# One-hots without GpSimd in a routing stage, and routing operations spread between the dots and sums of an expert stage

## The diff under test

- Routing stage: GpSimd's multiplication is gone. VectorE writes the one-hots of the second key half in one operation of 4 x 128 columns, and those of the first half in four operations of 128 columns, each of which compares and multiplies by the weight at once, with both scalars read from a column of `picksT`. The ring of one-hots has 5 places instead of 3. A tile's picks are transposed and copied at the start of the slot, ahead of the next queries.
- Expert stage: the class `Router`, which the routing stage has already, replaces `OldRouter`. Its operations are a generator; one step (for the keys, one operation of each half) is taken after each dot from the fourth on, the rest behind the dots. A sample head's route is taken in steps between the V sums. The weights of the next unit come after the fifth V sum, a sample head's after the second dot of the next unit. A tile's last two steps come between the dots of the next unit, and ScalarE's exponentials ahead of other GELUs.

```diff
-        AB = s.sb("AB", [P, 3, 2, BATCH, KEYS])
+        AB = s.sb("AB", [P, HOTS, 2, BATCH, KEYS])
...
-                        if b >= 3:
-                            dve.wait_ge(g_summed, b - 2)
+                        if b >= HOTS:
+                            dve.wait_ge(g_summed, b - HOTS + 1)
                         cells = slice(b % BATCHES * BATCH, (b % BATCHES + 1) * BATCH)
-                        dve.tensor_tensor(AB[:, b % 3, :, :, :],
-                                          iota[:, :].unsqueeze(1).unsqueeze(1).broadcast_to([P, 2, BATCH, KEYS]),
-                                          picksT[:, 0:2, cells].unsqueeze(3).broadcast_to([P, 2, BATCH, KEYS]),
-                                          ALU.is_equal).then_inc(hot_ready, 1)
+                        dve.tensor_tensor(AB[:, b % HOTS, 1, :, :],
+                                          iota[:, :].unsqueeze(1).broadcast_to([P, BATCH, KEYS]),
+                                          picksT[:, 1, cells].unsqueeze(2).broadcast_to([P, BATCH, KEYS]),
+                                          ALU.is_equal)
+                        for c in range(BATCH):
+                            cell = b % BATCHES * BATCH + c
+                            last = dve.tensor_scalar(AB[:, b % HOTS, 0, c, :], iota[:, :], picksT[:, 0, cell:cell + 1],
+                                                     picksT[:, 2, cell:cell + 1], ALU.is_equal, ALU.mult)
+                        last.then_inc(hot_ready, 1)
...
-            @block.gpsimd
-            def _(pool):
-                for b in range(DENSE * BATCHES):
-                    pool.wait_ge(hot_ready, b + 1)
-                    pool.wait_ge(pT_ready, b // BATCHES + 1)
-                    cells = slice(b % BATCHES * BATCH, (b % BATCHES + 1) * BATCH)
-                    pool.tensor_tensor(AB[:, b % 3, 0, :, :], AB[:, b % 3, 0, :, :],
-                                       picksT[:, 2, cells].unsqueeze(2).broadcast_to([P, BATCH, KEYS]),
-                                       ALU.mult).then_inc(A_ready, 1)
...
-                        pe.wait_ge(A_ready, b + 1)
+                        pe.wait_ge(hot_ready, b + 1)
...
-        r_ = OldRouter(s)
+        r_ = Router(s, s.sb("iota", [P, TOP]))
...
                 for U in range(ALL):
                     ahead = [n for n in range(PART * (U + 1), PART * (U + 2)) if n < EXPERT_TILES]
+                    if U % 4 == 3 and U < UNITS:
+                        exps(route_at["sample", U // 4])
                     for n in ahead[0:2]:
                         gelus(n)
-                    act.wait_ge(dots_ready, U + 1)
+                    act.wait_ge(u_used, (U + 1) * TOP)
                     act.activation(act_d[:, :], dots[:, :], ACT.Gelu).then_inc(gelu_ready, 1)
-                    for n in ahead[2:3]:
-                        gelus(n)
                     if U + 1 < UNITS:
                         exps(route_at["unit", U + 1])
-                    for n in ahead[3:]:
+                    for n in ahead[2:]:
                         gelus(n)
...
+                def route(c, to, ready):
+
                     dve.wait_ge(sc_in[c % SC], 16 * (c // SC + 1))
-                    r_.keys(dve, ch, sc[:, c % SC, :, :])
+                    halves = [r_.top16(dve, ch, None, sc[:, c % SC, half, :], r_.top[:, c % 2, half, :], r_.pos[:, c % 2, half, :])
+                              for half in range(2)]
+                    for _, n in zip(*halves):
+                        yield
+                    ch.need(n)
                     dve.sem_inc(keys_done, 1)
-
-                def route_pairs(to, ready):
-                    r_.sums(dve, ch).then_inc(best_ready, 1)
-                    r_.places(dve, ch, sel[:, :, :])
-                    dve.scalar_tensor_tensor(out=to, in0=sel[:, 0, :], scalar=float(KEYS), in1=sel[:, 1, :],
+                    yield from r_.pairs(dve, ch, c, best_ready)
+                    dve.scalar_tensor_tensor(out=to, in0=r_.sel[:, 0, :], scalar=float(KEYS), in1=r_.sel[:, 1, :],
                                              op0=ALU.mult, op1=ALU.add).then_inc(ready, 1)
...
                 for U in range(ALL):
                     tile = U // HEADS if U < UNITS else TILES_G
                     steps = dense(U) if U < UNITS else iter(())
+                    picks = route(route_at["unit", U + 1], idx[1 - U % 2][:, :], idx_ready) if U + 1 < UNITS else iter(())
                     dve.wait_ge(h_in[tile % 2], 16 * (tile // 2 + 1))
                     for k in range(TOP):
                         dve.wait_ge(landed[k], U * 32 + 16)
                         dve.tensor_tensor_reduce(ring[:, k, :], ring[:, k, :], h[:, tile % 2, :], 1.0, 0.0,
                                                  ALU.mult, ALU.add, dots[:, k:k + 1]).then_inc(u_used, 1)
-                        if k in (3, 7, 11, 15):
+                        if k in (3, 7, 11):
                             next(steps, None)
-                    dve.wait_ge(u_used, U * TOP + TOP)
-                    dve.sem_inc(dots_ready, 1)
-                    if U + 1 < UNITS:
-                        route_keys(route_at["unit", U + 1])
+                        if k == 1 and sample is not None:
+                            route_weights(route_at["sample", sample], samples_head(sample)[1])
+                            sample = None
+                        if k >= 3:
+                            next(picks, None)
+                        if k >= 5:
+                            next(end, None)
+                    next(picks, None)
+                    next(steps, None)
+                    for _ in picks:
+                        pass
                     dve.wait_ge(gelu_ready, U + 1)
...
                     ch.link(dve.tensor_tensor(coef[:, :], act_d[:, :], weights, ALU.mult))
-                    if U + 1 < UNITS:
-                        route_pairs(idx[1 - U % 2][:, :], idx_ready)
...
                     next(steps, None)
+                    if U < UNITS and U % 4 == 2:
+                        sample = U // 4
+                        picks = route(route_at["sample", sample], samples_head(sample)[0], smp_ready)
                     for k in range(TOP):
                         add_v(U, k)
                         if k in (3, 8, 12):
                             next(steps, None)
+                        if k == 4 and U + 1 < UNITS:
+                            route_weights(route_at["unit", U + 1], w[1 - U % 2][:, :])
+                        next(picks, None)
...
-                    if U + 1 < UNITS:
-                        route_weights(route_at["unit", U + 1], w[1 - U % 2][:, :])
-                    if U < UNITS and U % 4 == 2:
-                        c = route_at["sample", U // 4]
-                        to_idx, to_w = samples_head(U // 4)
-                        route_keys(c)
-                        route_pairs(to_idx, smp_ready)
-                        route_weights(c, to_w)
                     if U < UNITS and U % HEADS == HEADS - 1:
                         total(U)
-                        finish(tile, P, G2p[:, :])
+                        dve.sem_inc(acc_ready, 1)
+                        end = finish(tile, P, G2p[:, :])
```

More of the change, by code:

```diff
@@ L1981 @@
 BATCHES = P // BATCH
+HOTS = 5
 HALF = P // 2
 H_BATCHES = HALF // BATCH
[L1986 to L2053, removed]
@@ L2173, in peer_routes @@
         (consts_in, wq_in, wq_rest_in, turned, hT_ready, q_summed, q_ready, s_summed, s_ready, keys_done, best_ready,
-         ex_ready, picked, p_turned, pT_ready, hot_ready, A_ready, g_summed, g_read, own) = (s.sem(n) for n in (
+         ex_ready, picked, p_turned, pT_ready, hot_ready, g_summed, g_read, own) = (s.sem(n) for n in (
              "consts_in wq_in wq_rest_in turned hT_ready q_summed q_ready s_summed s_ready keys_done best_ready "
-             "ex_ready picked p_turned pT_ready hot_ready A_ready g_summed g_read own").split())
+             "ex_ready picked p_turned pT_ready hot_ready g_summed g_read own").split())
         g_stored = [s.sem(f"g_stored{n}") for n in range(2)]
@@ L2197, in batches @@
             return range((DENSE - 1) * BATCHES, DENSE * BATCHES)
+        first_slots = [r for r in range(ROUTES + 2) for b in batches(r) if b % BATCHES == 0]
+        assert len(first_slots) == DENSE and all(b % BATCHES == 0 for r in first_slots for b in batches(r)[:1])
         def turn_slot(k):
@@ L2300, in _ @@
                 for r in range(ROUTES + 2):
+                    if r in first_slots:
+                        act.wait_ge(p_turned, first_slots.index(r) + 1)
+                        act.copy(picksT[:, :, :].rearrange("p a n -> p (a n)"), t_b[:, 0:3 * P]).then_inc(pT_ready, 1)
                     if r + 1 < ROUTES:
@@ L2308, in _ @@
                     for b in batches(r):
[L2309 to L2312, removed]
                         half = b // H_BATCHES
@@ L2427, in _ @@
                 for r in range(ROUTES + 2):
+                    if r in first_slots:
```

(60 more changed lines are left out.)

## The computation

```python
q = (xt @ lp['peer_wq']).reshape(M, PEER_HEADS, 2, PEER_QHALF)
s = jnp.einsum('mhpd,hpnd->mhpn', q, lp['peer_keys'])
s1, i1 = lax.top_k(s[:, :, 0], PEER_TOPK)
s2, i2 = lax.top_k(s[:, :, 1], PEER_TOPK)
cand = (s1[..., :, None] + s2[..., None, :]).reshape(M, PEER_HEADS, PEER_TOPK * PEER_TOPK)
cidx = (i1[..., :, None] * PEER_NKEYS + i2[..., None, :]).reshape(M, PEER_HEADS, PEER_TOPK * PEER_TOPK)
top, j = lax.top_k(cand, PEER_TOPK)
idx = jnp.take_along_axis(cidx, j, axis=-1).reshape(M, PEER_HEADS * PEER_TOPK)
wts = jax.nn.softmax(top, axis=-1).reshape(M, PEER_HEADS * PEER_TOPK)
...
u = jnp.take(pu, ii, axis=0)
act = jax.nn.gelu(jnp.einsum('md,mkd->mk', xx, u), approximate=False)
vv = jnp.take(pv, ii, axis=0)
return jnp.einsum('mk,mkd->md', (act * ww).astype(xx.dtype), vv)
```

## The kernel as it stood

| | before |
|---|---|
| time, median of 3 runs | 4925.6 us (4917.78 to 4930.88) |
| the profiled execution: its time, its span | 4924.38 us, 4922.6 us |
| busy: TensorE, VectorE | 4320.8 us (88%), 3258.4 us (66%) |
| busy: ScalarE, GpSimd | 1123.4 us (23%), 1691.8 us (34%) |
| DMA moved | 1012.28 MB, mean 206 GB/s |
| granted TensorE clock, mean | 0.934 |
| G's batches in the routing stage (first one-hot to last) | 2428.1 to 2895.1 us |

### Profiler output for the unedited kernel

One profiled execution on the slowest core, in us unless ns is written; L12 is line 12 of the kernel. 1 busy time (PEld: TensorE's weight loads), 2 busy tenths in 40 slices (PEclk: granted clock), 3 DMA queues, 4 the chain that ended last, 5 costly groups with the idle time before them and its releaser, 6 DMA issues. The chain is left out here.

```text
span 4922.6 us, 80274 instructions
## 1 busy us (share of the span) xinstructions
PE 4320.8 (88%) x30920; PEld 2969.4 (60%) x30920; DVE 3258.4 (66%) x6400; ACT 1123.4 (23%) x2257; POOL 1691.8 (34%) x1412
## 2 busy tenths in 40 slices
PE   6999999985888888996988769999999999989980
PEld 5999998664777776653977744444444444434430
DVE  4232332545666662112897758999999999999998
ACT  2000000434555552124233331101111101111101
POOL 0000000001212220000143356675767576666766
PEclk9999999667999999998999889999999999999995
DMA  5422224211211103114023169999999999999998
GB/s 200 172 105 95 93 89 140 94 59 57 79 40 31 31 26 133 70 52 160 28 85 88 47 211 395 373 406 367 393 388 388 355 406 372 408 352 403 378 348 307
DMA packets 350538, 1012.28 MB, mean 206 GB/s; under 512 B 39084, under 2 KB 122988, under 8 KB 344696
## 3 DMA queue, kind: packets, MB, share of 16 engines
q0 software_dynamic: 156672, 570.49, 29.9%
q1 hardware_dynamic: 193528, 437.24, 24.5%
HBM read 903.69 MB, written 103.92 MB: 205 GB/s over the span
## 5 line engine op out<-in xcount | busy, mean ns | idle before, releaser
L2808 PE MATMUL peer_s_b<-dense_hT_d,peer_ut 128*128 128x512 f32 x2048 | 901.5, 593 | 24.9 <-DMA peer_ut<-in_peer_ut 24.9
L2591 POOL DMA_INDIRECT peer_ring<-in_peer_v,peer_idx x544 | 742.6, 1365 | 289.1 <-issue 160.7
L2585 POOL DMA_INDIRECT peer_ring<-in_peer_u,peer_idx x544 | 580.6, 1067 | 386.6 <-DVE peer_acc L2708 165.1
L2808 PEld LDWEIGHTS peer_s_b<-dense_hT_d,peer_ut 128*128 128x128 f32 x2048 | 389.9, 190 | 515.8 <-issue 490.7
L1568 POOL TENSOR_TENSOR rw_An<-rw_abT,rwc_rw_join 128x256 f32<-128x256 f32 x160 | 134.5, 847 | 1620.0 <-DVE rw_abT L1481 1284.5
L2708 DVE SCALAR_TENSOR_TENSOR peer_acc<-peer_ring,peer_coef,peer_acc 128x1024 f32<-128x1024 f32 x534 | 654.3, 1285 | 0.0
L2747 DVE CUSTOM_DVE_ANT_0 peer_ring<-peer_ring,peer_h 128x1024 f32<-128x1024 f32 x544 | 633.7, 1220 | 2.4 <-DVE peer_h L2724 1.0
L2818 PE MATMUL peer_held<-peer_vt,peer_mix 128*128 128x512 f32 x1024 | 480.0, 613 | 71.4 <-DVE peer_mix L2658 71.4
L57 PE MATMUL proj_acc<-proj_hT_high,proj_w_low 128*128 128x352 f32 x1584 | 514.8, 325 | 16.2 <-DVEq L403 16.2
L58 PE MATMUL proj_acc<-proj_hT_low,proj_w_high 128*128 128x352 f32 x1584 | 509.6, 322 | 0.0
L59 PE MATMUL proj_acc<-proj_hT_high,proj_w_high 128*128 128x352 f32 x1584 | 509.0, 321 | 0.0
(11 more groups left out here) (436 smaller groups left out, 6848.4 us busy)
## 6 DMA issues: line engine op xcount, KB each, us to landing
peer_ut<-in_peer_ut SPq DMA_DIRECT2D x128, 512.0 KB, 9.5
peer_vt<-in_peer_v SPq DMA_DIRECT2D x128, 512.0 KB, 11.1
pT<-proj_o SPq DMA_DIRECT2D x66, 528.0 KB, 3.0
front_w<-in_w_in SPq DMA_DIRECT2D x66, 512.0 KB, 4.0
G<-route_G SPq DMA_DIRECT2D x32, 1024.0 KB, 9.3
peer_gt<-G SPq DMA_DIRECT2D x64, 512.0 KB, 7.5
ahead_room<-in_w_ada SPq DMA_DIRECT2D x16, 1024.0 KB, 6.4
peer_ring<-in_peer_u,peer_idx POOLq DMA_INDIRECT x544, 11.2
```

What stands on the lines that cost most here:

```text
L2585: pool.indirect_dma_start(out=ring[:, k, :], out_offset=None, in_=t["peer_u"], in_offset=bass.IndirectOffsetOnAxis(ap=idx[U % 2][:, k:k + ...
L2591: pool.indirect_dma_start(out=ring[:, k, :], out_offset=None, in_=t["peer_v"], in_offset=bass.IndirectOffsetOnAxis(ap=idx[U % 2][:, k:k + ...
L2808: last = pe.matmul(s_b[:, n % 2, :], ut[:, n % UT, k, :], hT_d[:, k, :], start=(k == 0), stop=(k == KD - 1))
```

## Expected

The prediction took VectorE's path, with its gaps between dependent routing operations, as the expert stage's bound, TensorE next; GpSimd's link added to routing batches. 4,925.6 - 85 - 60 = 4,780 us, 8 times in 10 between 4,715 and 4,845.

## Measured

The edit saved 3.1% of the run time.

| | before | after |
|---|---|---|
| time, median of 4 runs | 4928.24 us (4917.78 to 4933.86) | 4773.93 us (4771.9 to 4777.95) |
| span of the profiled execution | 4922.6 us | 4776.2 us |
| first query product, routing stage | 2327.3 us | 2331.0 us |
| first expert score on TensorE | 2924.3 us | 2884.9 us |
| last held sum with V on TensorE starts | 4787.3 us | 4643.6 us |

The ratio is 0.969, with a 95% interval of 0.9672 to 0.9708: 154 us faster in the medians, 146 in the two profiled executions. A held sum with V is one that stays in PSUM to the end of the stage; the very last sum with V starts a little later, at 4792.1 and 4651.6 us.

A forecast was written before the change was run, and what follows sets the result against it.

The forecast's parts named there:

- 85 us in the expert stage: Expert stage: gain taken from spreading routes and moving a tile's last steps, limited by TensorE; 85 us.
- 60 in the routing stage: Routing stage: gain taken over 128 one-hot batches and cheaper weight scaling, with TensorE's queries as next limit; 60 us.
- The two main causes named: Expert stage: VectorE's gaps between dependent routing operations, 85 us; routing stage: GpSimd's link in each one-hot batch, 60 us.
- a saving of 3.4 to 4 us per route: Expert stage: each of 40 routes, spread between dots and V sums, shortens VectorE's path, 135 to 160 us in all.
- some 15 us: Expert stage: moving a tile's last steps takes some 15 us more off VectorE's path, beyond the routes.
- TensorE as the next limit: Expert stage: TensorE's idle 4.3% allows 80 us, and a clock of 1.00 instead of 0.98 perhaps 20 more.
- three resources are nearly full at once: Expert stage, per 500 us: VectorE busy 468, TensorE 478, DMA at share 0.99 moving 385 GB/s.
- the batch 1.35: Routing stage: VectorE's one-hot batch, half the comparison (about 0.75) plus four 128-wide operations at 0.15 each, about 1.35 us.
- the way to slower: Routing stage: narrow operations cost 0.9 us each, 350 us over 128 batches, expert stage gaining nothing; some 5,275 us; slower 0.03.

## Review

### Why the prediction was right

The forecast was 4,780 us, from 85 us in the expert stage and 60 in the routing stage; measured were 4773.93 us, with 104 and 43 us in the traces. The two main causes named were the right ones, but that the sum came within 6 us is partly luck: 19 us too few in the one stage and 17 too many in the other nearly cancel.

- **The main cause of the gain is that VectorE no longer stands still between routing operations that depend on each other.** A route is the chain of small VectorE operations that picks the experts of 128 tokens and one head; its first ten operations (the keys) take the 16 best of each of two halves. The forecast took a saving of 3.4 to 4 us per route from comparing a route in one piece (11.2 us) with two interleaved ones (7.8 us). The mechanism holds; what a route saves is bounded only from below, because TensorE caps the gain. With each route in one piece again and every other part of the change kept, the kernel took 4880.1 us instead of 4773.93, and the expert stage 1,865.9 us as against 1,863.1 before the change and 1,758.7 after it. With only the ten key operations of each route reordered, so that the two halves take turns, it took 4806.14 us: the keys shrank from 4.79 to 2.68 us and 74 us came back, with nothing spread. The trace shows why: a 0.29 us maximum is followed by the search that needs it only after 0.44 us, while two independent maxima take 0.47 us together. The last 32 us came with spreading the operations between dots and V sums. How much of them is the same cause was not separated, for the dots' waits for gathered rows fell as well, from 19.5 to 2.3 us.

The Trainium skill's page "VectorE: DVE Perf Modes", section "The DRAIN you can't avoid", says that the next operation does not start until the pipeline is empty, and that leaving out semaphores does not change this; it adds that an operation that is not held starts earlier. The trace agrees with the addition: the second of two independent maxima adds 0.18 us to the first one's 0.29. Letting such operations take turns was worth 74 us of a 4,880 us kernel without one operation less.

- **That some 15 us would come from a tile's last steps stays open.** The forecast counted them, beyond the routes, on VectorE's path. They did go from the path: VectorE waited 13.2 us for ScalarE there before the change, and no longer when these steps were moved. But with these and the other small moves in place, and each route in one piece, the kernel gained nothing in the expert stage. In that kernel 12.6 us of waits for gathered U rows came in, and 9 us because the second half of the keys had to wait for the first, so it does not show what the moved steps are worth by themselves.

- **TensorE as the next limit was right, its size slightly low.** The forecast capped the expert gain by TensorE's idle 4.3%, 80 us, and perhaps 20 more from the clock, and then took only 85. After the change TensorE is busy 500 of 500 us at a granted clock of 1.00, and the whole 104 came. The cap follows from the same rows: 1,166 products pass in 500 us without idling, so the stage's 4,096 take 1,756 us, and from the first one's start to the last one's it took 1,766.7 (1,758.7 up to the last held sum). The clock was part of the size: in the stage before, one stretch with TensorE busy for 13.21 of 22 us had a mean granted clock of 0.77, so it was at 1.2 GHz for part of it; after, each stretch read from 2900 to 4500 us shows 1.00, which is 2.4 GHz.

- **That TensorE alone limits is only just true.** With a sixteenth of its expert work left out, the kernel before did not move (4924.76 against 4926.08 us), and the kernel after gained 16 us, not the 110 that the work takes: VectorE (482 of 500 us busy) and the DMA (413 GB/s, share 1.02) are then nearly full, and which of the two holds it was not separated. The forecast's word that three resources are nearly full at once describes the kernel after better than the kernel before.

- **The routing stage's 60 us were too many, and the narrow operations cost more than estimated.** For a batch of one-hots the forecast gave each of the four 128-column operations that replace GpSimd's multiplication 0.15 us, an estimate with no row behind it, and the batch 1.35. In the trace they last 336 ns and follow each other every 0.26 us or so (four in 1.11 us), so a batch takes VectorE 1.63 us, more than the 1.57 of the old comparison. 0.28 us times 128 batches is 36 us more on VectorE than was counted. That part of it makes the missing 17 us is likely, but no run priced it by itself. The gain that is there comes from GpSimd: with its multiplication put back the kernel took 4808.92 us, 35 us more, 29 of them in the routing stage of the traces. Five places for one-hots instead of three and earlier transposes of the picks, which the forecast left out, gave 14. The far larger cost named as the way to slower, 0.9 us for each narrow operation, was in truth the wait for GpSimd: the 16-column scaling that it was taken from fell from 906 to 234 ns once GpSimd was idle in that stage, and took 590 again with the multiplication back. In the kernel before, it took 233 to 235 ns wherever no multiplication of GpSimd overlapped it, and 820 to 1,043 where one did.

The Trainium skill's page "SBUF — State Buffer", section "Who interferes with whom", describes a pair of SBUF ports that VectorE and GpSimd share, and says that a VectorE instruction with two SBUF inputs contends with a GpSimd instruction that reads SBUF. The trace agrees: in the kernel before, the same 1,024-column comparison takes 1,224 to 1,227 ns where no multiplication of GpSimd overlaps it and up to 2,065 ns where one does; with the multiplication put back and five places, where they meet most, it takes 1,732 ns on average.

### What to carry to other kernels

Where an engine sets the pace and yet is busy for only 94%, look in its timeline at the start of each operation against the end of the one it needs: here ten short operations went from 4.79 to 2.68 us because two independent streams took turns, without any work removed. When a change is taken back in parts, check that the parts that come back are as they were: here one order of the keys cost 9 us that the kernel before did not pay. Cap the gain beforehand by the next engine, and get its true rate from a stretch in which it never idles. And take the price of an operation on VectorE from a stretch in which GpSimd is doing what it will do there afterwards.

### What the runs showed of the hardware

- Two independent maxima over 128 columns take 0.47 us together, one of 0.29 us followed by an operation that needs it holds VectorE for 0.44 us until that one starts.
- A comparison and multiplication of 128 columns with two scalars from columns lasts 336 ns and repeats every 0.26 us or so, whereas 512 columns with broadcast operands last 682 ns: four narrow operations (1.11 us) cost more than one comparison that is as wide as all four.
- In the kernel before, VectorE's 16-column scaling takes 233 to 235 ns where no GpSimd multiplication overlaps it and 820 to 1,043 ns where one does; GpSimd's own multiplication of 512 columns takes 1,033 to 1,038 ns where no VectorE operation overlaps it and up to 2,109 ns beside one.
- The DMA engines show a share of 0.99 at 385 GB/s and 1.02 at 409 and 413 GB/s. A share near 1 was therefore no proof that no more could be moved.
